# Sixteen-head attention: values formed token-major before the pairs, value projections and value transposes out of the pair loop

**Trace summary.** How to read it: one execution, slowest core, us unless ns; L and a number is a source line. 1 busy time by engine, 2 the same in 40 slices (tenths; PEclk the granted TensorE clock), 3 DMA queues, 4 the chain that set the end, 5 groups by cost and what they waited for, 6 DMA issues and landing times.

```text
span 1935.2 us, 22795 instructions
## 1 busy us (share of the span) xinstructions
PE 1915.5 (99%) x9094; PEld 1549.9 (80%) x9094; DVE 960.5 (50%) x1671; ACT 728.1 (38%) x1188; POOL 738.6 (38%) x313
## 2 busy tenths in 40 slices
PE   9999999999999999999999999999999999999998
PEld 7777888888887777788888888887767888888887
DVE  6663554441026545374544104797676755555202
ACT  6654422222235444442222223335664433333221
POOL 2333244444451233424444444343212444444442
PEclk9999999999999999999999999999999999999999
DMA  4522123222231222213222223332111222232332
GB/s 162 174 66 77 55 98 98 98 99 98 92 126 55 80 93 90 96 58 98 98 95 94 96 97 110 109 98 77 44 45 55 98 93 94 96 98 98 98 98 88
DMA packets 53305, 178.61 MB, mean 92 GB/s; under 512 B 5808, under 2 KB 8000, under 8 KB 52944
## 3 DMA queue, kind: packets, MB, share of 16 engines
q1 hardware_dynamic: 46928, 165.14, 25.7%
q10 hardware_dynamic: 6272, 12.02, 1.8%
HBM read 175.00 MB, written 6.33 MB: 94 GB/s over the span
## 4 chain that ended last, share of the span: by engine, by line
PE 93%; DVE 4%; issue 1%; ACT 1%; DMA 1%; POOL 0%; SPq 0%; DVEq 0%; ACTq 0%
PE bank L410 26%; PE bank L412 26%; PE bank L411 26%; PE bank L1563 2%; PE bank L1548 1%; PE bank L1167 1%; PE bank L1161 1%; PE bank L1162 1%; PE bank L2006 1%; PE bank L854 1%; PE bank L909 1%; PE bank L1043 1%; PE bank L1526 1%; DVE tmp L1063 1%; PE bank L1054 1%
## 5 line engine op out<-in xcount | busy, mean ns | idle before, releaser
L390 POOL TENSOR_TENSOR wlo<-raw,whi 128x1024 fp32r<-128x1024 f32 x284 | 683.6, 2408 | 1153.0 <-ACT whi L385 1153.0
L385 ACT ACTIVATE whi<-raw 128x1024 fp32r<-128x1024 f32 x286 | 303.0, 1060 | 831.4 <-PE bank L412 811.6
L410 PE MATMUL bank<-hh,whi 128*128 128x512 f32 x1384 | 543.0, 392 | 1.2 <-DVE tmp L523 1.2
L412 PE MATMUL bank<-hh,wlo 128*128 128x512 f32 x1384 | 538.8, 389 | 0.0
L411 PE MATMUL bank<-hl,whi 128*128 128x512 f32 x1384 | 538.7, 389 | 0.0
L410 PEld LDWEIGHTS bank<-hh,whi 128*128 128x128 f32 x1384 | 259.8, 188 | 63.7 <-issue 9.1
L412 PEld LDWEIGHTS bank<-hh,wlo 128*128 128x128 f32 x1384 | 259.8, 188 | 54.7
L411 PEld LDWEIGHTS bank<-hl,whi 128*128 128x128 f32 x1384 | 259.9, 188 | 53.2 <-issue 0.5
L523 DVE TENSOR_TENSOR tmp<-bank,rs 128x512 f32<-128x512 f32 x155 | 106.0, 689 | 237.5 <-PE bank L412 223.6
L410 PE MATMUL bank<-fh,whi 128*128 128x512 f32 (+1 forms) x504 | 194.4, 386 | 0.0
L412 PE MATMUL bank<-fh,wlo 128*128 128x512 f32 (+1 forms) x504 | 194.4, 386 | 0.0
(11 more groups left out here) (302 smaller groups left out, 2430.5 us busy)
## 6 DMA issues: line engine op xcount, KB each, us to landing
raw<-stream SPq DMA_DIRECT2D x307, 512.0 KB, 3.4
bias_scratch<-rel_scratch ACTq DMA_DIRECT2D x1, 4096.0 KB, 18.9
biasB<-bias_scratch ACTq DMA_DIRECT2D x16, 256.0 KB, 2.8
w<-w_in ACTq DMA_DIRECT2D x2, 1024.0 KB, 6.0
x<-x_in SPq DMA_DIRECT2D x3, 512.0 KB, 9.1
out<-y SPq DMA_DIRECT2D x8, 128.0 KB, 1.8
out<-y ACTq DMA_DIRECT2D x8, 128.0 KB, 1.9
x<-x_in SPq DMA_DIRECT2D x2, 256.0 KB, 5.5
```

The source lines that it names most:

```text
L385: e.activation(slot[u][0][:, :], raw[u % 2][:, :], ACT.Copy).then_inc(*w_hi.done(u))
L390: e.tensor_tensor(slot[u][1][:, :], raw[u % 2][:, :], slot[u][0][:, :].bitcast(F32), ALU.subtract)\
L410: e.matmul(o, wh, h, start=first, stop=False)
L412: return e.matmul(o, wl, h, start=False, stop=last)
```

**Timings so far.**

- median of 3 runs: 1937.43 us (1937.2 to 1937.83)
- the profiled execution's span: 1935.2 us
- PE busy: 1915.5 us (99%)
- PEld, DVE, ACT, POOL busy: 1549.9, 960.5, 728.1, 738.6 us
- granted TensorE clock, mean: 0.999 of full speed
- chain that ended last: PE 93%, DVE 4%, issue, ACT and DMA 1% each
- weight transfers: 307 of 512 KB, 3.4 us from issue to landing

**Computes.**

```python
def shared_kv(x, g_src, w_kv):
    kv = (rms_norm(x, g_src) @ w_kv).reshape(B, S, 2, B_HEADS, B_HEAD_DIM)
    return gather_band(kv[:, :, 0]), gather_band(kv[:, :, 1])

def chunked_mixer(h, k_band, v_band, w_q, rel_table, w_o):
    q = (h @ w_q).reshape(B, n_c, CHUNK, B_HEADS, B_HEAD_DIM)
    s = jnp.einsum('bnqhd,bnkhd->bnhqk', q, k_band)
    s = s * (B_HEAD_DIM ** -0.5) + bias[None, None]
    s = jnp.where(valid[None, :, None, None, :], s, -jnp.inf)
    p = jax.nn.softmax(s, axis=-1)
    return jnp.einsum('bnhqk,bnkhd->bnqhd', p, v_band).reshape(...) @ w_o
```

**Patch.** The values of all 16 heads are formed before the pairs and token-major: for a group of 8 heads (512 value features) and a tile of 128 tokens, the tokens of h (128x128 of hh or hl) are the stationary operand and 512 columns of the value weights stream. The value weights are repacked into eight units, each with two k and 512 columns. Group 0 (four token tiles in four banks) is formed in the join in the place of the four projections; group 1 follows, with the spread of the norm's factor in it; then k and q of pair 0. h2h and h2l are no longer made in the join but behind it. Values are evicted with the factor of each token as a scalar per partition, into vB[0] and vB[1], which hold all heads; vtmpB, the value transposes and their copies go. In each pair TensorE does: scores, k of p+1, the wait for the mins, q of p+1 with the probability transposes after its third k, times v. ACT rounds two units at the end of each pair but the last and none between the exponentials and the copies; in the first part it makes five roundings in `join_root_act` and the h2 loop, and three behind them. Pair 7 has all of output block 0 up to k = 6 ahead of its transposes. qB and vB move to other places. `join_pe` loses its "second" argument; this and the calls that follow from it are left out here.

```diff
--- before.py
+++ after.py
@@ -79,8 +79,11 @@
         for m in range(KD):
             yield tile("mla_o", m, KD)
         yield from ffn_units("gate0", "up0", "down0")
+        for half in range(2):
+            for kk in range(KD // 2):
+                yield [("kv", 2 * kk + r, [(D + 512 * half + c * P, D + 512 * half + (c + 1) * P)])
+                       for r in range(2) for c in range(4)]
         for p in range(PAIRS_B):
-            yield tile("kv", KD + p, KD)
             yield tile("kv", p, KD)
             yield tile("b_q", p, KD)
         for m in range(KD):
@@ -255,9 +258,9 @@
     h2h = sb("h2h", [P, KD, T], R2, F32R)
     h2l = sb("h2l", [P, KD, T], R2 + 16 * KB, F32R)
     R3 = R2 + 32 * KB
-    qB = [sb(f"qB{b}", [P, T], R3 + 2 * KB * b) for b in range(2)]
-    kB = [sb(f"kB{b}", [P, T], R3 + 4 * KB + 2 * KB * b) for b in range(2)]
-    vB = [sb(f"vB{b}", [P, QT, P], R3 + 8 * KB + 2 * KB * b) for b in range(2)]
+    qB = [sb(f"qB{b}", [P, T], C + 10 * KB + 2 * KB * b) for b in range(2)]
+    kB = [sb(f"kB{b}", [P, T], R3 + 2 * KB * b) for b in range(2)]
+    vB = [sb(f"vB{g}", [P, QT, T], (R3 + 4 * KB, C + 2 * KB)[g]) for g in range(2)]
     probsB = [sb(f"probsB{j}", [P, 1280], R3 + 12 * KB + 5 * KB * j) for j in range(2)]
     PTB = [sb(f"PTB{h}", [P, 1280], Y + 5 * KB * h) for h in range(2)]
     vtmpB = sb("vtmpB", [P, T], Y + 10 * KB)
...
@@ -1236,23 +1235,24 @@
         e.scalar_tensor_tensor(x[:, k, :], tmp[tb][:, :], gg(post, k), x[:, k, :], ALU.mult, ALU.add)\
             .then_inc(*joined.done((key, k)))
 
-    def join_dve(e, key, before, post, gain, through, second=None):
+    def join_dve(e, key, before, post, gain, through, between=None):
         e.wait_ge(*summed.at((before, "inverse")))
         join_tile(e, key, post, 0)
         for k in range(KD):
             if k + 1 < KD:
                 join_tile(e, key, post, k + 1)
             dve_low(e, hl[:, k, :], x[:, k, :], gg(gain, k), hh[:, k, :], (key, k))
-            if second:
-                dve_low(e, h2l[:, k, :], x[:, k, :], gg(second, k), h2h[:, k, :], (key, "second", k))
             if k >= 2:
                 add_square(e, key, k - 1, through)
         add_square(e, key, KD - 1, through)
-        join_root_dve(e, key)
-
-    def join_root_dve(e, key):
+        join_root_dve(e, key, between)
+
+    def join_root_dve(e, key, between=None):
         e.wait_ge(*made.at((key, "root")))
         e.reciprocal(stat[:, 16:20], stat[:, 16:20]).then_inc(*stats.done((key, "tokens")))
+        if between:
+            e.wait_ge(*stats.at((key, "tokens")))
+            between()
         e.wait_ge(*made.at((key, "inv")))
 
 
...
+    V_BANK = ((0, 1, 3, 5), (2, 4, 7, 0))
+
+    def values_high_pe(e, u, g, k, t):
+
+        bk = bank[V_BANK[g][t]]
+        for w in slot[u]:
+            e.matmul(bk[:, :], hh[:, k, t * P:(t + 1) * P], w[:, (k % 2) * T:(k % 2 + 1) * T],
+                     start=k == 0 and w is slot[u][0], stop=False, skip_group_check=True)
+
+    def values_low_pe(e, u, g, k, t):
+        return e.matmul(bank[V_BANK[g][t]][:, :], hl[:, k, t * P:(t + 1) * P], slot[u][0][:, (k % 2) * T:(k % 2 + 1) * T],
+                        start=False, stop=k == KD - 1, skip_group_check=True)
+
     def b_first_pe(e):
-        join_pe(e, "j1", ((3, ("vB", 0), False), (0, ("kB", 0), False), (1, ("qB", 0), True), (5, ("vB", 1), False)))
-        project_and_root_pe(e, 7, hh, hl, ("kB", 1), "j1")
+        for k in range(KD):
+            if k % 2 == 0:
+                u = next_unit(e)
+            for t in range(QT):
+                if k:
+                    e.wait_ge(*high.at(("j1", k)))
+                else:
+                    e.wait_ge(*high.at(("j1", "half", t // 2)))
+                values_high_pe(e, u, 0, k, t)
+            if k == KD - 1:
+                e.wait_ge(*formed.at(("j1", "sq", KD - 1)))
+                token_sums_pe(e, 6, tmp[7], True, True).then_inc(*summed.done(("j1", KD - 1)))
+            e.wait_ge(*low.at(("j1", k)))
+            for t in range(QT):
+                mm = values_low_pe(e, u, 0, k, t)
+                if k == KD - 1:
+                    mm.then_inc(*(proj.done(("vt", 0, t), ("unit", u)) if t == QT - 1 else proj.done(("vt", 0, t))))
+            if k % 2 and k < KD - 1:
+                mm.then_inc(*proj.done(("unit", u)))
+        for k in range(KD):
+            if k % 2 == 0:
+                u = next_unit(e)
+            if k == 1:
+                spread_tokens_pe(e, 6, "j1", 16)
+            for t in range(QT):
+                if k == 0 and t == QT - 1:
+                    e.wait_ge(*evicted.at(("vt", 0, 0)))
+                values_high_pe(e, u, 1, k, t)
+                mm = values_low_pe(e, u, 1, k, t)
+                if k == KD - 1 and t < QT - 1:
+                    mm.then_inc(*proj.done(("vt", 1, t)))
+            if k % 2:
+                mm.then_inc(*(proj.done(("vt", 1, QT - 1), ("unit", u)) if k == KD - 1 else proj.done(("unit", u))))
+        e.wait_ge(*evicted.at(("vt", 0, QT - 1)))
+        project(e, 5, hh, hl, ("kB", 0))
+        e.wait_ge(*low.at(("j1", "second", KD - 1)))
+        project(e, 1, h2h, h2l, ("qB", 0))
 
     def b_first_act(e):
-        join_act(e, "j1", "kvsrc", (bank[2], bank[4]), "pre1")
+        join_act(e, "j1", "kvsrc", (bank[2], bank[4]))
         load_bias(e, 0, 0)
         load_bias(e, 0, 1)
+        for k in range(KD):
+            e.activation(h2h[:, k, :], x[:, k, :], ACT.Copy, scale=gg("pre1", k)).then_inc(*high.done(("j1", "second", k)))
+            if k in (1, 4, 6):
+                round_unit(e)
+        for _ in range(3):
+            round_unit(e)
+
+    def values_dve(e, g):
+        for t in range(QT):
+            e.wait_ge(*proj.at(("vt", g, t)))
+            e.tensor_scalar(vB[g][:, t, :], bank[V_BANK[g][t]][:, :], stat[:, 16 + t:17 + t], None, ALU.mult)\
+                .then_inc(*evicted.done(("vt", g, t)))
 
     def b_first_dve(e):
-        join_dve(e, "j1", ("F0", "down"), "fpost0", "kvsrc", (bank[2], bank[4]), "pre1")
-        dve_scale(e, 1, rs[0], qB[0][:, :], ("qB", 0))
-        dve_scale(e, 0, rs[0], kB[0][:, :], ("kB", 0))
-        dve_scale(e, 3, rs[0], vtmpB[:, :], ("vB", 0))
-        e.wait_ge(*proj.at(("kB", 1)))
-        dve_scale(e, 7, rs[0], kB[1][:, :], ("kB", 1))
-        dve_scale(e, 5, rs[0], values_of(1)[:, :], ("vB", 1))
+        join_dve(e, "j1", ("F0", "down"), "fpost0", "kvsrc", (bank[2], bank[4]), lambda: values_dve(e, 0))
+        for k in range(KD):
+            dve_low(e, h2l[:, k, :], x[:, k, :], gg("pre1", k), h2h[:, k, :], ("j1", "second", k))
+        values_dve(e, 1)
+        for bk, dst, key in ((5, kB[0], ("kB", 0)), (1, qB[0], ("qB", 0))):
+            e.wait_ge(*proj.at(key))
+            dve_scale(e, bk, rs[0], dst[:, :], key)
 
     def b_pe(e):
         b_first_pe(e)
         for p in range(PAIRS_B):
             more = p + 1 < PAIRS_B
-            e.wait_ge(*evicted.at(("qB", p) if p else ("vB", 0)))
+            e.wait_ge(*evicted.at(("qB", p)))
             pair_scores_pe(e, ("B", p), qB[p % 2], kB[p % 2])
-            if p == 0:
-                e.wait_ge(*evicted.at(("vB", 1)))
-                project(e, 5, h2h, h2l, ("qB", 1))
-                b_values_pe(e, 0)
-                e.wait_ge(*stats.at(((("B", 0), 1), "min", 1)))
-                b_values_pe(e, 1)
-                e.wait_ge(*spread.at(("vB", 0)))
-            elif more:
-                e.wait_ge(*evicted.at(("vB", p + 1)))
+
+            def transposes():
+                if p:
+                    e.wait_ge(*low.at(("B", p - 1)))
+                pair_transposes_pe(e, ("B", p), probsB)
+            if more:
                 project(e, 5, hh, hl, ("kB", p + 1))
                 e.wait_ge(*stats.at(((("B", p), 1), "min", 1)))
-                project(e, 6, h2h, h2l, ("qB", p + 1))
-                e.wait_ge(*evicted.at(("kB", p + 1)))
-                b_values_pe(e, p + 1)
+                project(e, 6, h2h, h2l, ("qB", p + 1), between={3: transposes})
             else:
                 e.wait_ge(*low.at(("B", p - 1)))
-                out_blocks_pe(e, u, 0, (5, 6))
+                u = next_unit(e)
+                out_blocks_pe(e, u, 0, range(7))
                 e.wait_ge(*stats.at(((("B", p), 1), "min", 1)))
                 u1 = next_unit(e)
                 out_blocks_pe(e, u1, 1, range(4))
-            if p:
-                e.wait_ge(*low.at(("B", p - 1)))
-            pair_transposes_pe(e, ("B", p), probsB)
-            if more:
-                e.wait_ge(*(spread.at(("vB", p + 1)) if p else evicted.at(("qB", 1))))
-            if p + 2 < PAIRS_B:
-                project(e, 5, hh, hl, ("vB", p + 2))
-            elif more:
-                u = next_unit(e)
-                out_blocks_pe(e, u, 0, range(5))
-            else:
+                transposes()
                 out_blocks_pe(e, u1, 1, (4, 5, 6))
-            pair_times_v_pe(e, ("B", p), lambda k, h: vB[p % 2][:, k, 64 * h:64 * h + 64], PTB)
```

(53 more changed lines are left out.)

6 lines of the change are left out of this document (2 added, 4 removed).

**Effect.** New time over old: 1.0126, so slower.

| | before | after |
|---|---|---|
| median of the runs | 1937.63 us (1937.2 to 1937.89, 4 runs) | 1961.74 us (1961.1 to 1962.77, 4 runs) |
| ratio, 95% interval | | 1.0126 (1.0113 to 1.0138) |
| profiled execution | 1935.2 us | 1959.8 us |
| mean granted TensorE clock | 0.999 | 0.994 |

The account below looks back on a forecast made before the run. TensorE, never idle in pairs 1 to 6, was taken as the bound. 57.8 + 23.2 + 6 x 21.85 + 16.6 = 228.7 against 209.64 adds 19.1 to 1935.2; with 2.2 for the median, 1956.5 us, range 1942 to 1968.

Parts of the forecast that it names:

- TensorE's work alone: Join to pair 7 without softmax waits: 57.8 to first scores, 17.98 a pair, 16.6 for pair 7, 200.3 us together.
- the upper bound of 0.6 us: Value matmuls with h as weight: at most 0.003 us each above the assumed 0.227, over 192 matmuls.
- the steps of 2.65 and 2.72: Join, per k: VectorE falls from 3.31 to 2.65 us, so TensorE's 2.72 becomes the bound.
- The new wait for qB(0): Ahead of the first scores, TensorE waits for q of pair 0 to be evicted: 1.0 us (0.85 to 1.3).
- The gain of 9.3: Whole stage: what TensorE's work alone would save, 200.3 against 209.64 us, if nothing waited.
- The hold: Pairs 0 to 6: exponentials queue behind a rounding waiting for the k projection; 3.9 us of waiting, pairs of 21.85.
- Rival (a): Pairs 0 to 6: exponentials not held, a rounding or slot being miscounted; 1928 us, chance 0.12.
- Rival (c): Pairs: exponentials held but released earlier, wait half as long, 2 us a pair; 1943 us, chance 0.06.
- The collision that the range allowed for: Head 0's normalising meeting GpSimd's weight pass: about 0.7 us a pair, 5 us as upper bound, outside the sum.
- rival (b): Pairs held and TensorE's clock falls in the waits; chance 0.06 in most pairs, in the first alone within range.

Follow-up runs that it names:

- experiment 1: Changed kernel with two roundings instead of three behind the h2 loop, the third moved behind each pair's exponentials: 1928.55 us, 0.9954 of before.
- Experiment 7: On top of experiment 1, h2's high and low parts put back into the join: 1932.80 us.
- 2: Kernel before the change, with the rounding that waits for the k projection put ahead of the exponentials in pairs 1 to 6: 1937.37 us, ratio 1.0000.
- experiment 5: Changed kernel with probability transposes after six k-blocks of the q projection instead of three, ScalarE's order untouched: 1942.98 us, 1.0029 of before.
- experiment 4: Changed kernel with idle matmuls filling TensorE's wait ahead of head 0's transposes, 13 calls in pairs 1 to 6, 19 in pair 0: 1956.32 us.
- experiment 3: Changed kernel with idle matmuls in TensorE's wait, 26 calls in pairs 1 to 6, 38 in pair 0, twice the wait: 1971.66 us.

**Why the prediction was right, and where it was short.**

**TensorE's work alone.** Forecast 57.8 for the join to the first scores, 17.98 for a pair, 16.6 for pair 7; measured 57.45, 17.98 (experiment 1) and 16.62. The matmuls with h as the weight run at the spacing of the others: 84 of group 1 behind the spread took 19.15 (603.98 to 623.13), or 0.228, and the upper bound of 0.6 us wasn't needed. TensorE took over from VectorE as the bound of the join, as the steps of 2.65 and 2.72 said: of the 57.45 us it is idle for 0.8, all ahead of the first scores. Experiment 7 gives this term its size of 4.2. The new wait for qB(0) was put at 1.0; it shows as 0.8 of idle time, and as 0.94 when read like the forecast, from where the next matmul could have started (634.02) to the scores (634.96). The gain of 9.3 that the work alone should give is 9.7 in the stage's stretches of experiment 1 (199.94 against 209.64) and 8.9 in the medians, because that trace starts the join 0.9 later.

**The hold.** Read off the code as a count of roundings and a turn of slots, and priced from rows of the old pair: rounding 0.26 after k, first exponential at 9.15, heads ready at 11.48 and 13.66, transposes done at 15.95, pair 21.85. Measured 9.16, 11.47 (the reciprocal at 671.12), 13.65 and 15.93, pair 21.84. Experiment 1 takes it away, 2 shows it without a price where the cover is long, 5 changes its price by the length of the cover. Rival (a) is out in the changed kernel and is what experiment 1 measures: its 1928 came as 1928.55. Rival (c), a wait half covered, was put at 1943 (the sum as written, 209.64 - 9.3 + 15, is that of the stage; 1943 is 1937.4 with the same change). That experiment 5 measures 1942.98 bears nothing out: there the cover is longer, the exponentials come no earlier.

**GpSimd's pass.** It ran from 668.98 to 671.34 and the normalising started at 671.33, at its undisturbed 1.27, against 3.41 for head 0 before. The collision that the range allowed for didn't come, but by a hair: the pass ended 0.01 us behind the start of the normalising, and VectorE's busy time is 9.23 or 9.24 us in all of pairs 1 to 6. What a meeting would have cost here, no run shows.

**The clock, the term that was mis-sized.** The forecast left the clock to rival (b) and to the range and took none of it into the sum. With the clock held up (experiment 4) the nine stretches add up to 228.4 against the forecast's 228.7, and the time is 1956.32 against 1956.5: the hold and its price were right, and what was missing is the clock. Of the 4.55 by which the nine stretches exceed the sum, pair 0 gave 1.5 and pairs 2, 4 and 5 together 3.4, less 0.35 that the join was faster. In four of seven pairs the clock fell, at 0.9 to 1.5 each; no run shows the size at which (b) and the upper end of the range, 1968, took a fall. TensorE in pair 0, where the wait is longest, and in pair 2:

```profile
648.51 4.87 PE L1548 MATMUL bank<-cst,probsB 128*128 128x128 f32 x20 [3.40 <-DVE probsB L477]
653.02 0.78 PE L413 MATMUL bank<-h2h,whi 128*128 128x512 f32 x1
653.60 0.63 PE L414 MATMUL bank<-h2l,whi 128*128 128x512 f32 x1
654.02 0.63 PE L415 MATMUL bank<-h2h,wlo 128*128 128x512 f32 x1
654.45 0.46 PE L413 MATMUL bank<-h2h,whi 128*128 128x512 f32 x1
```

```profile
695.70 2.77 PE L1548 MATMUL bank<-cst,probsB 128*128 128x128 f32 x10 [0.21 <-DVE probsB L477]
698.12 0.77 PE L413 MATMUL bank<-h2h,whi 128*128 128x512 f32 x1
```

In pair 0 the transposes start 0.226 apart and the matmuls of 512 columns behind them up to 0.43 apart, against 0.105 and 0.227 at a granted clock of 1.00: half the pace. When the clock fell is in the stretches of half a microsecond (the columns of the earlier trace rows), of pair 0 and then of pair 2:

```profile
647.40:647.90 0.50, 0.00 (x0) 0.00 (x0) 0.04 (x1) 0.50 (x3) 0.00 (x0) 0.85 1.14 123
653.90:654.40 0.50, 0.50 (x2) 0.36 (x2) 0.00 (x0) 0.00 (x0) 0.00 (x0) 0.50 0.00 0
694.90:695.40 0.50, 0.50 (x6) 0.35 (x4) 0.23 (x2) 0.50 (x3) 0.00 (x0) 1.00 0.82 156
695.90:696.40 0.50, 0.39 (x2) 0.11 (x2) 0.50 (x3) 0.43 (x2) 0.00 (x0) 0.50 0.84 344
698.90:699.40 0.50, 0.50 (x3) 0.41 (x3) 0.00 (x0) 0.05 (x1) 0.00 (x0) 0.95 0.00 0
```

In pair 0 it fell within the wait, at about 647.7, and was back behind the first matmuls of q (0.50 up to 654.40, 0.83 from there to 654.90, then 1.00). In pair 2 the wait of 1.98 us had ended at 693.60, and head 0's transposes still ran at full pace; it fell at about 695.5, among the transposes, in pairs 4 and 5 likewise 1.6 and 2.7 us after the wait's end (0.91 in 739.50:740.00, 0.80 in 763.50:764.00, and 0.50 behind both). From the last matmul of the third k-block to the fall TensorE had done nothing but wait and transpose.

A fall costs little here. Ten transposes and two matmuls ran slow in pair 2. Head 1's transposes have gaps at the full clock too (0.21 and 0.26 in pair 1), in which they wait for VectorE's tiles, and the slower pace fills these first: from the first of them to the next matmul it is 1.72 us in pair 1 (673.86 to 675.58) and 2.42 in pair 2 (695.70 to 698.12), where ten at half the pace would have lost 1.05. The next two matmuls lose another 0.38. Together this is the 1.07 by which pair 2 is longer than pair 1.

The likelihood was too low: falls in most pairs had 0.06, and they came in four of seven. That the time still lay in the range is owed to their small price. In pair 0 the clock fell while TensorE was idle (3.40 us in all), but in pairs 2, 4 and 5 TensorE was at work again when it fell. Nor does the idle time tell pairs 1, 3 and 6, which kept their clock, from 2, 4 and 5: it is the same 1.98 us in all six. What decided between them stays open.

**What to carry to other kernels.**

ScalarE worked its queue in order (the rounding started at 667.84 and the exponentials behind it, whose mins were done at 664.91), so a step that recycles a buffer (here the rounding of a weight tile) must not stand ahead of latency-critical work if it waits for something that comes later than that work's inputs; count such steps when a schedule is changed, because one call more at the start shifts every wait behind it by one place. Whether it costs anything is decided by the cover of the engine that sets the end: compare when the held result arrives with when it is asked for, and do that again when a change takes work out from between, since a hold that was free in the long schedule cost 33 us in the short one, of which 28 are the waits and 5 the clock that fell behind them. A gain worked out from removed work is a gain only if the chain that was hidden under that work is walked through again.

**What the runs showed of the hardware that was not expected.**

The granted clock fell to 0.50 of full speed in pairs (2, 4 and 5) in which TensorE was idle for only 1.98 us at a stretch, and it fell among the transposes behind that stretch; in equal pairs (1, 3 and 6) it stayed at 1.00. Filling the first 2.9 us kept it at 1.00 in all of them (1956.3 against 1961.7 us). And one call of a 128-column float32 matmul of the filling (ones times the identity) appears as two records of 0.112 us each (26 calls are 52 records and 5.8 us in experiment 3), so it costs 0.22, while a float32 transpose of the same size is one record of 0.105 (20 in 2.11 us). The trace before had it already: the 32 records of the earlier trace rows are the 16 calls of line 604.
